# One PSUM bank for attention outputs, three for scores, and a tile's first values product put off by one step

## The chip, the cores and the metric

The kernel runs on the eight cores of one Trainium2 chip as one program. No core waits for another. The metric is device time in microseconds (us) of the slowest core. Each core has TensorE (PE in the rows; its weight loads are PEld), VectorE (DVE), ScalarE (ACT), GpSimd (POOL) and SyncE, whose queue (SPq) issues nearly all transfers. TensorE writes its results into PSUM, which has eight banks of 512 float32 values per partition; VectorE and ScalarE read them from there.

## What is computed

One layer of a hybrid decoder: 2 sequences of 4096 tokens, 2048 wide. Half of the width is attention with 8 heads of 128, the other half a state-space mixer, then an output projection and a gated feed-forward part. The change lies in the attention, where a query sees its own block of 256 keys and the three earlier blocks whose mean key it matches best:

```python
def moba_attention(q, k, v, rel_bias):
    k_mean = jnp.mean(k_blocks, axis=3)
    ...
        gate = jnp.einsum('bhqd,bhnd->bhqn', qc, k_mean).astype(jnp.float32)
        gate = jnp.where(jnp.arange(nb) < blk, gate, -jnp.inf)
        _, sel = lax.top_k(gate, n_sel)
        ...
        p = jax.nn.softmax(logits, axis=-1).astype(v.dtype)
        ...
        return (jnp.einsum('bhqtk,bhqtkd->bhqd', p_sel, v_sel)
                + jnp.einsum('bhqk,bhkd->bhqd', p_own, v_own))
```

## The kernel before

Each core holds one sequence and one quarter of its tokens as queries (1026 with a halo), and computes keys and values for all 4096 positions. The program is a row of stages that end in a meeting of all engines; the attention stage (`heads_pe`, `heads_act`, `heads_dve`, `heads_pool`, `heads_sp`) is the third, and the only one that the change touches.

The stage walks over 8 heads, and in each over 9 tiles of 114 queries. A tile takes 7 or 8 **steps** (the first four tiles of a head 7, the other five 8), each over up to 512 keys: 68 steps a head, 544 in all. Scores are computed for all key blocks, and unselected blocks are weighed down to nothing. Every engine runs the same loop over `k` and issues its own part of it, in a fixed order.

TensorE, at `k`:

1. the scores S(k) into bank `B_S[k % len(B_S)]` (line 1225), after the exponentials of step k-2 have read that bank;
2. the transposed and weighted probabilities T(k-11) (line 1236), up to four small matmuls into one of the two banks `B_T`, after the copies of step k-13 out of that bank;
3. `fill`: a share of the next head's projections (lines 1200, 1205, 1209, 1212), of a gate (1184) or of a modulation row (1190), in the banks `B_J`;
4. the product with the values PV(k-13) (line 1251), up to four matmuls that add into the tile's output bank, `B_O[n % 2]` for tile n. The first one of tile n waits until ScalarE has copied out tile n-2.

The lags are `LAG, LPV = 11, 2`. ScalarE, at `k`: the exponentials `Pb` of step k (line 1273, two of 256 columns), at a tile's last step a small `wsel` (1278); every third step until step 387 a scaling of `wP` (1282), in the last head every fourth step a conversion `wo` (1289); the copy `PT` of step k-11 if that number is even (1296); evictions of projections (`KT` 1307, `q` 1314); and at the step after a tile's last product, as the last thing of that step, the tile's output `osb` (1322). VectorE, at `k`: the block maxima `bneg` of step k (1348), at a tile's last step the bias addition `ssb` (1343) ahead of them, the copy `PT` of odd steps (1365), evictions of values (`Vaug` 1373) and the gate's selection (1376 to 1387), and the reciprocal `rl` of a tile's sum (1400), which the output copy waits for. A semaphore of each engine counts its steps; a wait names the step that it needs.

The numbers of a tile's output: if its last product is issued at TensorE's step K, ScalarE copies it out at the end of its own step K+1, and before the change the next tile's first product stands in TensorE's step K+1 as well, into the other bank.

Of the kernel before, what the change touches and what calls it, by code (L numbers as in the profile page):

```python
# [7 lines left out]
AF = mybir.ActivationFunctionType  # L8
# [13 lines left out]
NQ, TQ, Q0 = 1026, 114, 3070  # L22
# [73 lines left out]
def build_nc():  # L96
# [31 lines left out]
    PS = [nc.alloc_psum_tensor("ps%d" % i, [128, 512], F32) for i in range(8)]  # L128
# [840 lines left out]
    Vv = [v.rearrange("p (t c) -> p t c", c=130) for v in Vaug]  # L969
# [3 lines left out]
    PT = [M.tile("PT%d" % i, 4 * TQ, BF16) for i in range(4)]  # L973
# [5 lines left out]
    osb = [M.tile("osb%d" % i, 128, F32) for i in range(4)]  # L979
# [4 lines left out]
    rl = [M.tile("rl%d" % i, 2, F32) for i in range(2)]  # L984
# [8 lines left out]
    accP = M.tile("accP", 2048, F32)  # L993
    brow = M.tile("brow", 2048, F32)

    B_S, B_T, B_O, B_J = [0, 1], [2, 3], [4, 5], [6, 7]
    LAG, LPV = 11, 2

    NB = [(Q0 + (i + 1) * TQ - 1) // 256 + 1 for i in range(NOWN)]
    NK = [(Q0 + (i + 1) * TQ - 1) // 128 + 1 for i in range(NOWN)]  # L1000

    def pieces(i):
        far = NB[i] - 2
        return [(b, min(2, far - b)) for b in range(0, far, 2)] + [(far, 2)]
# [3 lines left out]
    tiles = [(h, i) for h in range(8) for i in range(NOWN)]  # L1008
    steps = [(h, i, s) for h, i in tiles for s in range(NST[i])]
    where = {x: k for k, x in enumerate(steps)}  # L1010
    NSTEP = len(steps)
# [13 lines left out]
    for h in range(8):  # L1025
        for n, item in enumerate(ITEMS):
            k = n - len(ITEMS) - 1 if h == 0 else (h - 1) * PERHEAD + n * (PERHEAD - 2) // len(ITEMS)
# [6 lines left out]
    def piece_step(n):  # L1034
        return 4 + 3 * n if n < NPC else 7 * PERHEAD + 2 + 2 * (n - NPC)
# [13 lines left out]
    for i in range(len(LATE)):  # L1049
        k = piece_step(32 * i + 31) + 6  # L1050
# [17 lines left out]
    hp, ha, hv, hg = (Marks(nc, "h" + n) for n in "pavg")  # L1068

    def group_emptied(g):  # L1070
        h, kind, c = g
        if kind == "K":
            return ha.at("k", h, c, 1)
        if kind == "Q":
            return ha.at("q", h, c)
        if kind == "V":
            return hv.at("v", h, c)
        if kind == "R":
            return hv.at("r", h, c)
        return hv.at("g", h)  # L1080
# [91 lines left out]
    def heads_pe(pe):  # L1172
        def job(x):
            h, kind, c, j = x
            g = x[:3]
            n = gindex[g]
            ps = PS[B_J[n % 2]]
            if j == 0 and n >= 2:
                pe.wait_ge(*group_emptied(groups[n - 2]))
            if kind == "G":  # L1180
                pe.wait_ge(*ha.at("k", h, 7, 1))
                pe.wait_ge(*ha.at("q", h, 2))
                for i in range(NOWN):
                    mm = pe.matmul(ps[0:TQ, i * 16:(i + 1) * 16], q32[:, i * TQ:(i + 1) * TQ], ksum, start=True, stop=True)
                mm.then_inc(hp.sem, hp.step("J", *g))
                return
            if kind == "R":
                pe.wait_ge(*hg.at("a", h * 32 + 30))
                pe.wait_ge(*hg.at("a", h * 32 + 31))
                pe.matmul(ps[:, :], ones32, accP[:, c * 512:(c + 1) * 512], start=True, stop=True).then_inc(hp.sem, hp.step("J", *g))  # L1190
                return
            tc = c + 5 if kind == "Q" else c
            m = h * 8 + tc
            src = hTbv[m % NHB]
            if kind == "K":
                if j == 0:
                    pe.wait_ge(*hT_in.landed(m))
                    pe.wait_ge(*hg.at("w", h * 3))
                for kc in range(4 * j, 4 * j + 4):
                    mm = pe.matmul(ps[:, :], wqkvv[0][:, kc, :], src[:, kc, :], start=(kc == 0), stop=(kc == 15))  # L1200
            elif kind == "V":
                if c == 0 and j == 0:
                    pe.wait_ge(*hg.at("w", h * 3 + 1))
                for kc in range(16):
                    mm = pe.matmul(ps[:, j * 128:(j + 1) * 128], src[:, kc, j * 128:(j + 1) * 128], wqkvv[1][:, kc, :], start=(kc == 0), stop=(kc == 15))  # L1205
            elif c == 0:
                pe.wait_ge(*hg.at("w", h * 3 + 2))
                for kc in range(16):
                    mm = pe.matmul(ps[:, 0:2], wqkvv[2][:, kc, :], src[:, kc, 510:512], start=(kc == 0), stop=(kc == 15))
            else:  # L1210
                for kc in range(4 * j, 4 * j + 4):
                    mm = pe.matmul(ps[:, :], wqkvv[2][:, kc, :], src[:, kc, :], start=(kc == 0), stop=(kc == 15))  # L1212
            if j == 3 or (kind == "Q" and c == 0):
                mm.then_inc(hp.sem, hp.step("J", *g))

        for k in range(K0, K1):
            if 0 <= k < NSTEP:
                h, i, s = steps[k]
                b, n = pieces(i)[s]
                if s == 0 and i == 0:  # L1220
                    pe.wait_ge(*ha.at("k", h, 7, 1))
                    pe.wait_ge(*hg.at("q16", h))
                if k >= len(B_S):
                    pe.wait_ge(*ha.at("e", *steps[k - len(B_S)]))
                pe.matmul(PS[B_S[k % len(B_S)]][0:TQ, 0:n * 256], q16[h % 2][:, i * TQ:(i + 1) * TQ], KT[h % 2][:, b * 256:(b + n) * 256], start=True, stop=True).then_inc(hp.sem, hp.step("S", h, i, s))  # L1225
            if 0 <= k - LAG < NSTEP:
                h, i, g = steps[k - LAG]
                n = h * NOWN + i
                if g == 0:
                    pe.wait_ge(*hg.at("d", h, i))  # L1230
                if k - LAG >= 2:
                    pe.wait_ge(*turned(k - LAG - 2))
                ps = PS[B_T[(k - LAG) % 2]]
                for c in range(min(4, NK[i] - 4 * g)):
                    kt = 4 * g + c
                    mm = pe.matmul(ps[:, c * TQ:(c + 1) * TQ], Pb[n % 2][0:TQ, kt * 128:(kt + 1) * 128], dgv[n % 2][0:TQ, kt // 2, :], start=True, stop=True)  # L1236
                mm.then_inc(hp.sem, hp.step("T", h, i, g))
            for x in fill.get(k, []):
                job(x)
            if 0 <= k - LAG - LPV < NSTEP:  # L1240
                kk = k - LAG - LPV
                h, i, g = steps[kk]
                n = h * NOWN + i
                pe.wait_ge(*turned(kk))
                if g == 0 and n >= 2:
                    pe.wait_ge(*ha.at("o", *tiles[n - 2]))
                if g == 0 and i == 0:
                    pe.wait_ge(*hv.at("v", h, 7))
                for c in range(min(4, NK[i] - 4 * g)):
                    kt = 4 * g + c  # L1250
                    mm = pe.matmul(PS[B_O[n % 2]][0:TQ, 0:129], PT[kk % 4][:, c * TQ:(c + 1) * TQ], Vv[h % 3][:, kt, 0:129], start=(kt == 0), stop=(kt == NK[i] - 1))  # L1251
                mm.then_inc(hp.sem, hp.step("PV", h, i, g))

    def turned(kk):
        return ha.at("t", kk) if kk % 2 == 0 else hv.at("t", kk)
# [5 lines left out]
    def heads_act(act):  # L1261
        for k in range(K0, K1 + 1):
            if 0 <= k < NSTEP:
                h, i, s = steps[k]
                n = h * NOWN + i
# [13 lines left out]
            n, off = divmod(k - piece_step(0), 3)  # L1279
# [3 lines left out]
            n, off = divmod(k - piece_step(NPC), 2)  # L1283
            n += NPC
            if off == 0 and NPC <= n < NPC + NWO and n % 2 == 0:
                out, g = wo_piece(n)
# [3 lines left out]
            kk = k - LAG  # L1290
# [6 lines left out]
            for x in fill.get(k, []):  # L1297
                h, kind, c, j = x
# [16 lines left out]
            kk = k - LAG - LPV - 1  # L1315
            if 0 <= kk < NSTEP and steps[kk][2] == NST[steps[kk][1]] - 1:
                h, i, g = steps[kk]
                n = h * NOWN + i
                act.wait_ge(*hv.at("l", h, i))
                if n >= 4:  # L1320
                    act.wait_ge(*o_out.landed(n - 4))
                act.activation(out=osb[n % 4][0:TQ, :], in_=PS[B_O[n % 2]][0:TQ, 0:128], func=AF.Copy, scale=rl[n % 2][0:TQ, 0:1]).then_inc(ha.sem, ha.step("o", h, i))

    def heads_dve(dve):
        for i in range(3):
# [2 lines left out]
        for k in range(K0, K1):  # L1328
            if 0 <= k < NSTEP:
                h, i, s = steps[k]  # L1330
                n = h * NOWN + i
# [27 lines left out]
            kk = k - LAG  # L1359
# [6 lines left out]
            for x in fill.get(k, []):  # L1366
                h, kind, c, j = x
# [25 lines left out]
            kk = k - LAG - LPV  # L1393
            if 0 <= kk < NSTEP and steps[kk][2] == NST[steps[kk][1]] - 1:
                h, i, g = steps[kk]
                n = h * NOWN + i
                dve.wait_ge(*hp.at("PV", h, i, g))
                if n >= 2:
                    dve.wait_ge(*ha.at("o", *tiles[n - 2]))
                dve.reciprocal(out=rl[n % 2][0:TQ, 0:1], in_=PS[B_O[n % 2]][0:TQ, 128:129]).then_inc(hv.sem, hv.step("l", h, i))  # L1400

    def heads_pool(pool):
        ev = {}
# [704 lines left out]
```

## Time and profile before

| | |
|---|---|
| median of 3 runs | 3115.99 us (3106.53 to 3185.52) |
| the profiled execution, its own time | 3106.9 us |
| its span on the slowest core (core 4) | 3105.3 us |
| TensorE busy over the span | 2685.6 us, 86% |
| VectorE, ScalarE, GpSimd busy | 56%, 47%, 40% |
| attention stage on core 4, from the first scores | about 940 to 1984 us |

Rows of a timeline read: start, duration, engine, line, operation, out<-in, how many instructions were merged; in square brackets the time that the engine had been idle and who released it. Matmuls overlap in the records: a 114-row by 512-column one is shown as 0.38 to 0.40 us when the next starts 0.21 us after it. What bears on the time is when the next instruction could start.

### The profile page before, as it was taken

To read this page: it belongs to the slowest core of one execution; us is meant where nothing else is said; L and a number is where in the kernel's file an instruction comes from. 1 tells how busy PE (TensorE), PEld (TensorE's weight loads), DVE (VectorE), ACT (ScalarE), POOL (GpSimd) and SP (SyncE) were. 2 spreads that over 40 slices of the span, in tenths; PEclk is the share of its full clock that TensorE was granted. 3 is DMA by queue.
4 is the path that set the end of the run, shared out by engine and by line. 5 is a ranking of instruction groups with operands and counts; after the bars stand their busy time and mean duration, and the time that the engine had idled before them with its cause. 6 is when DMAs were issued, how large, how long until landed. Compare 5 with 4: busy or idle time off the path is not lost.

```text
span 3105.3 us, 61453 instructions; the slowest of 8 cores (3084.3 to 3105.3 us)
## 1 busy us (share of the span) xinstructions
PE 2685.6 (86%) x20607; PEld 1663.1 (54%) x20770; DVE 1747.7 (56%) x2558; ACT 1465.4 (47%) x3002; POOL 1227.4 (40%) x832
## 2 busy tenths in 40 slices
PE   8768888887478898988989984797999999999998
PEld 1134444445356666666666663564666666654443
DVE  0035565667506666666666764586777777751114
ACT  2167886543207787877777665542222222220001
POOL 0131111146406768778776345443222222214320
PEclk9889998998799999999999986798999999999999
DMA  9862243020378787778876426435444444438755
GB/s 318 274 218 94 98 144 114 27 89 28 105 273 286 259 284 248 272 256 279 266 243 240 165 94 193 140 160 187 151 150 149 151 154 155 153 110 275 250 180 214
DMA packets 106058, 578.05 MB, mean 186 GB/s; under 512 B 14184, under 2 KB 22648, under 8 KB 60936
## 3 DMA queue, kind: packets, MB, share of 16 engines
q1 hardware_dynamic: 94296, 536.35, 50.5%
q10 hardware_dynamic: 11456, 37.75, 3.4%
q8 instruction: 176, 2.88, 0.4%
q14 instruction: 130, 1.06, 0.1%
HBM read 525.25 MB, written 48.82 MB: 185 GB/s over the span
## 4 chain that ended last, share of the span: by engine, by line
PE 61%; DVE 11%; DMA 9%; ACT 9%; issue 8%; POOL 2%; ACTq 1%; POOLq 0%; DVEq 0%; SPq 0%
PE ps L1750 20%; PE ps L1833 6%; PE ps L1200 5%; PE ps L464 5%; PE ps L1205 5%; PE ps L1236 3%; PE ps L1681 3%; PE ps L1225 3%; PE ps L1251 3%; PE ps L297 3%; ACT Pb L1273 2%; DVE cv L666 2%; DMA wA<-w_ada 1%; DMA wP<-w_out 1%; PE ps L1212 1%
## 5 line engine op out<-in xcount | busy, mean ns | idle before, releaser
L1750 PE MATMUL ps<-h2T,wu 128*128 128x342 bf16 x4224 | 615.7, 308 | 2.0 <-POOLq L160 2.0
L1750 PEld LDWEIGHTS ps<-h2T,wu 128*128 128x128 bf16 x4224 | 409.0, 97 | 208.6 <-issue 2.2
L1273 ACT ACTIVATE Pb<-ps,bneg 114x256 bf16<-114x256 f32 x912 | 384.8, 481 | 165.5 <-DVE bneg L1348 153.4
L1348 DVE TENSOR_REDUCE bneg<-ps 114x2 f32<-114x512 f32 (+1 forms) x472 | 315.5, 671 | 255.6 <-PE ps L1225 218.1
L1733 POOL CAST wu<-wu 128x2048 bf16<-128x2048 f32 x88 | 166.8, 1896 | 427.1 <-PE ps L1750 420.7
L1760 ACT ACTIVATE ub<-ps 128x342 f32<-128x342 f32 x264 | 120.7, 457 | 455.3 <-PE ps L1750 455.3
L464 PE MATMUL ps<-hT,wx 128*128 128x512 bf16 x1340 | 325.1, 398 | 7.7 <-DVE S L697 2.8
L666 DVE SCALAR_TENSOR_TENSOR cv<-ubuf,sm,cv 128x512 f32<-128x512 f32 x258 | 208.0, 807 | 167.2 <-POOL ubuf L403 128.6
L1449 POOL TENSOR_TENSOR dg<-ident,wsel 114x1824 bf16<-114x1824 bf16 (+3 forms) x72 | 214.9, 2984 | 216.9 <-ACT wsel L1278 199.8
L1426 POOL TENSOR_TENSOR accP<-accP,wP 128x1024 f32<-128x1024 f32 x120 | 281.8, 2354 | 46.0 <-ACT wP L1282 45.0
L1200 PE MATMUL ps<-hTb,wk 128*128 128x512 bf16 x962 | 256.2, 397 | 46.6 <-DMA hTb<-hTd 40.3
L1225 PE MATMUL ps<-KT,q 128*114 128x512 bf16 (+1 forms) x544 | 216.4, 398 | 91.0 <-ACT Pb L1273 78.4
L1205 PE MATMUL ps<-wv,hTb 128*128 128x128 bf16 x4096 | 266.7, 219 | 0.0
L1773 DVE TENSOR_SCALAR cv<-ub,sm 128x1024 f32<-128x1024 f32 x88 | 157.9, 1794 | 160.0 <-ACT ub L1760 159.9
L1236 PE MATMUL ps<-dg,Pb 114*128 114x114 bf16 x2080 | 204.9, 221 | 44.1 <-ACT PT L1296 33.0
L1205 PEld LDWEIGHTS ps<-wv,hTb 128*128 128x128 bf16 x4096 | 238.7, 98 | 4.5 <-issue 0.3
L1833 PE MATMUL ps<-wd,aT 128*128 128x512 bf16 x1034 | 229.4, 381 | 11.8 <-DVEq L160 6.3
L1776 DVE SCALAR_TENSOR_TENSOR cv<-ub,sm,cv 128x1024 f32<-128x1024 f32 x176 | 227.5, 1292 | 18.7 <-DVE cv L1773 0.5
L464 PEld LDWEIGHTS ps<-hT,wx 128*128 128x128 bf16 x1376 | 137.3, 102 | 165.5 <-issue 35.0
L1251 PE MATMUL ps<-Vaug,PT 128*114 128x129 bf16 x2080 | 222.6, 230 | 0.3 <-DVE PT L1365 0.2
L1236 PEld LDWEIGHTS ps<-dg,Pb 114*128 114x128 bf16 x2080 | 153.4, 101 | 126.0 <-issue 88.4
L1251 PEld LDWEIGHTS ps<-Vaug,PT 128*114 128x114 bf16 x2080 | 189.1, 140 | 52.8 <-issue 5.8
(202 smaller groups left out, 3919.0 us busy)
## 6 DMA issues: line engine op xcount, KB each, us to landing
hTb<-hTd SPq DMA_DIRECT2D x64, 2048.0 KB, 12.0
wu<-w_up SPq DMA_DIRECT2D x88, 1024.0 KB, 4.7
wP<-w_ada SPq DMA_DIRECT2D x128, 512.0 KB, 8.4
wd<-w_down SPq DMA_DIRECT2D x44, 1024.0 KB, 6.0
wA<-w_ada SPq DMA_DIRECT2D x32, 1024.0 KB, 16.7
xt<-xl SPq DMA_DIRECT2D x32, 1024.0 KB, 6.4
wst<-w_qkv SPq DMA_DIRECT2D x24, 1024.0 KB, 10.6
bt<-btiles SPq DMA_DIRECT2D x72, 228.0 KB
```

The costliest lines, as they stand in the source:

```text
L464: mm = pe.matmul(PS[B_M[n % 2]][:, :], wxv[W_AT[u]][:, kc, :], hTv[tc % 2][:, kc, :], start=(kc == 0), stop=(kc == 15))
L666: dve.scalar_tensor_tensor(out=cv[n % 2], in0=ub[:, 4 - jj:516 - jj], scalar=cw_ssm[:, ct * 4 + 3 - jj:ct * 4 + 4 - jj], in1=cv[n % 2], op ...
L1200: mm = pe.matmul(ps[:, :], wqkvv[0][:, kc, :], src[:, kc, :], start=(kc == 0), stop=(kc == 15))
L1205: mm = pe.matmul(ps[:, j * 128:(j + 1) * 128], src[:, kc, j * 128:(j + 1) * 128], wqkvv[1][:, kc, :], start=(kc == 0), stop=(kc == 15))
L1225: pe.matmul(PS[B_S[k % len(B_S)]][0:TQ, 0:n * 256], q16[h % 2][:, i * TQ:(i + 1) * TQ], KT[h % 2][:, b * 256:(b + n) * 256], start=True, s ...
L1236: mm = pe.matmul(ps[:, c * TQ:(c + 1) * TQ], Pb[n % 2][0:TQ, kt * 128:(kt + 1) * 128], dgv[n % 2][0:TQ, kt // 2, :], start=True, stop=True)
L1251: mm = pe.matmul(PS[B_O[n % 2]][0:TQ, 0:129], PT[kk % 4][:, c * TQ:(c + 1) * TQ], Vv[h % 3][:, kt, 0:129], start=(kt == 0), stop=(kt == NK ...
L1273: act.activation(out=Pb[n % 2][0:TQ, (b + j) * 256:(b + j + 1) * 256], in_=src[0:TQ, j * 256:(j + 1) * 256], func=AF.Exp, bias=bneg[n % 3] ...
L1348: dve.tensor_reduce(out=bneg[n % 3][0:TQ, bs], in_=src[0:TQ, 0:nb * 256].rearrange("p (b t) -> p b t", b=nb), axis=AX.X, op=ALU.max, negat ...
L1426: pool.tensor_tensor(out=accP[:, half], in0=accP[:, half], in1=wP[n % NWP], op=ALU.add).then_inc(hg.sem, hg.step("a", n))
L1750: mm = pe.matmul(PS[m % 8][:, 0:342], wv[:, kc, :], h2Tv[:, kc, part * 342:(part + 1) * 342], start=(kc == 0), stop=(kc == 15))
L1833: mm = pe.matmul(PS[tok][:, :], aTv[:, ct, tok * 128:(tok + 1) * 128], wd16[n % ND16][:, ct % 4 * 512:(ct % 4 + 1) * 512], start=(ct == 0) ...
```

## The change

The eight banks are dealt out anew: scores get a third bank, attention outputs keep one. S(k) now waits for the exponentials of step k-3. The first product of tile n waits for the output copy of tile n-1. The product of a tile's first step is not issued in its own place but one step later, ahead of the second step's product, so one step of TensorE has no product and the next has two. VectorE's and ScalarE's queues keep their order and only read other banks.

```diff
-    B_S, B_T, B_O, B_J = [0, 1], [2, 3], [4, 5], [6, 7]
+    B_S, B_T, B_O, B_J = [0, 1, 5], [2, 3], 4, [6, 7]
     LAG, LPV = 11, 2
...
-            if 0 <= k - LAG - LPV < NSTEP:
-                kk = k - LAG - LPV
+            for kk in summed_at(k):
                 h, i, g = steps[kk]
                 n = h * NOWN + i
                 pe.wait_ge(*turned(kk))
-                if g == 0 and n >= 2:
-                    pe.wait_ge(*ha.at("o", *tiles[n - 2]))
+                if g == 0 and n >= 1:
+                    pe.wait_ge(*ha.at("o", *tiles[n - 1]))
...
-                    mm = pe.matmul(PS[B_O[n % 2]][0:TQ, 0:129], PT[kk % 4][:, c * TQ:(c + 1) * TQ], Vv[h % 3][:, kt, 0:129], start=(kt == 0), stop=(kt == NK[i] - 1))
+                    mm = pe.matmul(PS[B_O][0:TQ, 0:129], PT[kk % 4][:, c * TQ:(c + 1) * TQ], Vv[h % 3][:, kt, 0:129], start=(kt == 0), stop=(kt == NK[i] - 1))
                 mm.then_inc(hp.sem, hp.step("PV", h, i, g))
+
+    def summed_at(k):
+        kk = k - LAG - LPV
+        if not 0 <= kk < NSTEP or steps[kk][2] == 0:
+            return []
+        return [kk - 1, kk] if steps[kk][2] == 1 else [kk]
```

The output copy and the reciprocal name the one bank in the same way.

TensorE's queue at the first boundary between two tiles, before. The first row is the last product of tile 0 (step K = 19), the fifth the first product of tile 1; `ps0` to `ps7` are the banks, `KT` rows are scores, `dg` rows the transposes, `wv` and `wk` rows projections.

```order
L1251 MATMUL ps4<-Vaug0_153,PT2_165 114x129
L1225 MATMUL ps0<-KT0_152,q160_156 114x512
L1236 MATMUL ps3<-dg1_168,Pb1_162 128x114 x4
L1205 MATMUL ps7<-wv16_150,hTb1_145 128x128 x16
L1251 MATMUL ps5<-Vaug0_153,PT3_166 114x129 x4
L1225 MATMUL ps1<-KT0_152,q160_156 114x512
L1236 MATMUL ps2<-dg1_168,Pb1_162 128x114 x4
L1200 MATMUL ps6<-hTb2_146,wk16_149 128x512 x4
L1251 MATMUL ps5<-Vaug0_153,PT0_163 114x129 x4
L1225 MATMUL ps0<-KT0_152,q160_156 114x512
```

The same place in the kernel after the change:

```order
L1250 MATMUL ps4<-Vaug0_153,PT2_165 114x129
L1225 MATMUL ps5<-KT0_152,q160_156 114x512
L1236 MATMUL ps3<-dg1_168,Pb1_162 128x114 x4
L1205 MATMUL ps7<-wv16_150,hTb1_145 128x128 x16
L1225 MATMUL ps0<-KT0_152,q160_156 114x512
L1236 MATMUL ps2<-dg1_168,Pb1_162 128x114 x4
L1200 MATMUL ps6<-hTb2_146,wk16_149 128x512 x4
L1250 MATMUL ps4<-Vaug0_153,PT3_166 114x129 x4
L1250 MATMUL ps4<-Vaug0_153,PT0_163 114x129 x4
L1225 MATMUL ps1<-KT0_152,q160_156 114x512
```

The first product of tile 1 has moved from step K+1 to the end of step K+2 and writes `ps4`, the bank that the last product of tile 0 has just filled; the scores walk over `ps5`, `ps0`, `ps1`.

ScalarE's queue at the same place, after the change, from its step K up to the output copy of tile 0 (`osb`). It has the same rows before, apart from the scores' bank numbers.

```order
L1278 ACTIVATE Pb0_161<-ps1,bneg2_180 114x256 [waits hv,hp]
L1278 ACTIVATE Pb0_161<-ps1,bneg2_180 114x256
L1287 ACTIVATE wP1_196<-wP1_196,sc_silu_46 128x1024 [waits wp_in1]
L1301 ACTIVATE PT0_163<-ps2 128x456 [waits hp]
L1278 ACTIVATE Pb0_161<-ssb0_172,bneg2_180 114x256 [waits hv,hp]
L1278 ACTIVATE Pb0_161<-ssb0_172,bneg2_180 114x256
L1283 ACTIVATE wsel0_185<-tsel0_181,tmx0_183 114x14 [waits hv,hg]
L1327 ACTIVATE osb0_174<-ps4,rl0_187 114x128 [waits hv]
```

Nothing moves in this queue: the output copy still stands behind the exponentials of step K+1.

## Rows read from the trace of the kernel before

**Rows 1.** Windows: stretch, duration, busy us (instructions) per engine, PE clock, DMA.
```profile
940.00:1840.00 900.00, 816.33 (x8942) 596.06 (x9009) 600.64 (x1127) 680.40 (x1654) 610.79 (x279) 0.98 0.71 242
1840.00:1984.00 144.00, 81.64 (x666) 60.85 (x666) 79.51 (x150) 91.32 (x207) 87.47 (x35) 0.71 0.55 163
```

**Rows 2.** Waits of TensorE, 940 to 1840: total us, times, longest.
```profile
PE ps L1236 <- ACT PT L1296: 29.4, 56, 1.9
PE ps L1225 <- ACT Pb L1273: 26.1, 33, 2.5
```

**Rows 3.** Waits of all engines, 1840 to 1984 (the last head).
```profile
PE ps L1225 <- ACT Pb L1273: 52.3, 25, 11.3
...
ACT wo L1289 <- DMA wP<-w_out: 28.0, 3, 11.0
```

**Rows 4.** Groups, 940 to 1970: busy us, mean ns, idle before and releasers.
```profile
L1273 ACT ACTIVATE Pb<-ps,bneg 114x256 bf16<-114x256 f32 x912 | 384.8, 481 | 165.5 <-DVE bneg L1348 153.4 <-PE ps L1251 6.0 <-PE ps L1200 1.1
L1348 DVE TENSOR_REDUCE bneg<-ps 114x2 f32<-114x512 f32 (+1 forms) x472 | 315.5, 671 | 255.6 <-PE ps L1225 218.1 <-PE ps L1236 36.1 <-PE ps L1251 0.4
...
L1282 ACT ACTIVATE wP<-wP,sc_silu 128x1024 f32<-128x1024 f32 x128 | 147.1, 1149 | 1.2 <-DMA wP<-w_ada 1.2
L1296 ACT ACTIVATE PT<-ps 128x456 bf16<-128x456 f32 (+2 forms) x266 | 144.4, 543 | 0.0
...
L1322 ACT ACTIVATE osb<-ps,rl 114x128 f32<-114x128 f32 x70 | 26.2, 375 | 0.0
```

**Rows 5.** Timeline at the boundary behind tile (head 3, tile 3).
```profile
1404.98 0.38 PE L1225 MATMUL ps<-KT,q 128*114 128x512 bf16 x1
...
1406.53 0.84 ACT L1273 ACTIVATE Pb<-ps,bneg 114x256 bf16<-114x256 f32 x2
1406.53 0.27 PE L1225 MATMUL ps<-KT,q 128*114 128x256 bf16 x1
...
1407.24 0.56 ACT L1296 ACTIVATE PT<-ps 128x456 bf16<-128x456 f32 x1
...
1407.67 0.39 ACT L1322 ACTIVATE osb<-ps,rl 114x128 f32<-114x128 f32 x1
1407.74 0.40 PE L1251 MATMUL ps<-Vaug,PT 128*114 128x129 bf16 x4
...
1407.97 0.38 PE L1225 MATMUL ps<-KT,q 128*114 128x512 bf16 x1
```

**Rows 6.** Timeline at the boundary behind (head 4, tile 6).
```profile
1583.69 0.40 PE L1251 MATMUL ps<-Vaug,PT 128*114 128x129 bf16 x4
...
1583.81 1.15 ACT L1282 ACTIVATE wP<-wP,sc_silu 128x1024 f32<-128x1024 f32 x1
1584.06 0.40 PE L1225 MATMUL ps<-KT,q 128*114 128x512 bf16 x1
...
1584.85 0.55 ACT L1296 ACTIVATE PT<-ps 128x456 bf16<-128x456 f32 x1
...
1585.28 0.61 ACT L1314 ACTIVATE q<-ps 128x512 f32<-128x512 f32 x1
1585.54 0.36 PE L1236 MATMUL ps<-dg,Pb 114*128 114x114 bf16 x4 [1.08 <-ACT PT L1296]
...
1585.76 0.38 ACT L1322 ACTIVATE osb<-ps,rl 114x128 f32<-114x128 f32 x1
```

**Rows 7.** Timeline at the boundary behind (head 4, tile 7).
```profile
1603.31 0.48 ACT L1322 ACTIVATE osb<-ps,rl 114x128 f32<-114x128 f32 x1
...
1604.78 0.40 PE L1251 MATMUL ps<-Vaug,PT 128*114 128x129 bf16 x4
```

**Rows 8.** Timeline, the first and the last of the 71 boundaries.
```profile
976.21 0.35 ACT L1322 ACTIVATE osb<-ps,rl 114x128 f32<-114x128 f32 x1
976.61 0.40 PE L1251 MATMUL ps<-Vaug,PT 128*114 128x129 bf16 x4
...
1978.59 0.36 ACT L1322 ACTIVATE osb<-ps,rl 114x128 f32<-114x128 f32 x1
1978.60 0.64 PE L1251 MATMUL ps<-Vaug,PT 128*114 128x129 bf16 x4
```

More of the change, by code:

```diff
@@ L1321, in heads_act @@
                     act.wait_ge(*o_out.landed(n - 4))
-                act.activation(out=osb[n % 4][0:TQ, :], in_=PS[B_O[n % 2]][0:TQ, 0:128], func=AF.Copy, scale=rl[n % 2][0:TQ, 0:1]).then_inc(ha.sem, ha.step("o", h, i))
+                act.activation(out=osb[n % 4][0:TQ, :], in_=PS[B_O][0:TQ, 0:128], func=AF.Copy, scale=rl[n % 2][0:TQ, 0:1]).then_inc(ha.sem, ha.step("o", h, i))
     def heads_dve(dve):
@@ L1399, in heads_dve @@
                     dve.wait_ge(*ha.at("o", *tiles[n - 2]))
-                dve.reciprocal(out=rl[n % 2][0:TQ, 0:1], in_=PS[B_O[n % 2]][0:TQ, 128:129]).then_inc(hv.sem, hv.step("l", h, i))
+                dve.reciprocal(out=rl[n % 2][0:TQ, 0:1], in_=PS[B_O][0:TQ, 128:129]).then_inc(hv.sem, hv.step("l", h, i))
     def heads_pool(pool):
```

## The prediction, as put on record before the changed kernel ran

> **What bounds the stage now.** Only the attention stage changes, so I read it alone. The windows view comes first [rows 1]. From 940 to 1840 us (seven heads, with the next head's projections filling the steps) TensorE is busy 816 of 900 us, ScalarE 680, VectorE 601: TensorE is the bound, and 84 us of the stretch are its gaps. From 1840 to 1984 us the last head has no projections to fill with. TensorE is busy 82 of 144 us there, at a mean clock of 0.71, so part of the time at 1.2 GHz.
>
> Then the waits of TensorE [rows 2]. In the first seven heads it waits 26.1 us, in 33 places, for the exponentials that free a score bank, and 29.4 us in 56 places ahead of the transposes, for ScalarE's copy `PT`. The third bank aims at the first sum only. In the last head the wait for the exponentials is 52.3 us, but in the same stretch ScalarE stands 28.0 us, in three places, for a `w_out` transfer [rows 3]; its exponentials and TensorE's scores are queued behind that, and no bank brings the transfer sooner. So 52.3 - 28.0 = 24.3 us is what a bank can work on there, 26.1 + 24.3 = 50.4 us in all.
>
> The groups [rows 4] show what the two other engines do with their time: ScalarE is idle 165.5 us ahead of exponentials and VectorE 255.6 us ahead of its maxima, mostly for each other and for TensorE's scores. They are late in bursts, not short of time. A `wP` scaling costs 1.15 us, a `PT` copy 0.54, two exponentials 0.84 where they are merged in a timeline.
>
> **The change, part by part.**
>
> *The new wait.* Let K be the step of a tile's last product. Before, the next tile's first product asked for a copy that was a whole tile old, which cost nothing. Now it stands at the end of TensorE's step K+2 and asks for `osb`, the last thing in ScalarE's step K+1. The cost can be read from the trace of before at each of the 71 boundaries: the end of `osb`, plus the time from a release to the first matmul behind it, less the start of the product at K+2. That lag is 0.14 us: a `PT` copy ends at 1584.85 + 0.55 = 1585.40, and the transpose that waited for it starts at 1585.54 [rows 6].
>
> - An ordinary boundary [rows 5]: `osb` ends at 1407.67 + 0.39 = 1408.06, so the product could start at 1408.20 instead of 1407.74. Wait 0.46 us. The scores of step K+1 began at 1404.98 and 1406.53 is step K+2, so TensorE goes 1.55 us a step and is nearly two steps on when ScalarE has done one with a `wP` and a `PT` in it.
> - A loaded boundary [rows 6]: `wP`, `PT`, `q` and then `osb` until 1586.14. The product started at 1583.69 and could start at 1586.28. Wait 2.59 us.
> - One that costs nothing [rows 7]: 1603.79 + 0.14 is 0.85 us ahead of 1604.78.
> - The first is 0.09 and the last 0.49 us [rows 8].
>
> Done so for all 71: in the first seven heads (62 boundaries) 51 waits are positive and add up to 48.5 us; in the last head all 9 are, and add up to 21.4 us, of which 9.4 are one boundary that stands beside a transfer's wait.
>
> *The product that was moved.* Step K+1 has no product, so TensorE comes 0.23 us sooner to K+2 (1407.74 to the next scores at 1407.97 [rows 5]), and does that work behind the wait instead. Where the wait binds this adds 0.23 us: 51 x 0.23 = 12 us, 60 us in all for seven heads.
>
> *What absorbs it.* TensorE already stood idle close behind many boundaries, for the same ScalarE step. At the loaded one it waited 1.08 us ahead of the transposes of K+3 [rows 6]; once `osb` is done so is that copy. Taking off, boundary by boundary, the idle time of before that follows within step K+3 leaves 52 us; that of K+4 as well leaves 42. Which is right depends on the scores: S(K+3) was issued ahead of that idle and is now behind the wait, so in the 8-step tiles, where K+3 is the tile's last step with `ssb` ahead of its maxima, the chain scores, maxima, exponentials starts later than TensorE's own loss says, and some of the absorbed time returns. I take 47. Where TensorE was idle between K+1 and K+2 anyway the product's 0.23 us is not gained and so not lost; about 3 us. Seven heads: **+44 us**. The last head has more idle time right behind: of its 23 us 20 remain by the first count and 10 by the second. Nine of them are the transfer's, which TensorE waits for in any case, so I take **+10 us**.
>
> *The third score bank.* It lets S(k) go when e(k-3) is done. But in each step the next thing in TensorE's queue is T(k-11), which waits for the copy of step k-13, and for odd k that is ScalarE's, behind its exponentials of k-2. For these steps the bank only moves the stall one instruction on, and saves the scores' 0.21 us. For even k the stall goes, and meets the next step's transposes: if e(k-2) is x late, ScalarE needs 0.84 + 0.54 us more to free T(k-10), TensorE gets there 1.55 + 0.2 us later, so some 0.35 us of each stall vanish and the rest moves. Of the 26.1 us about 10 stand close behind a boundary and are counted as absorbed. Of the other 16 I take half, **-8 us**; the bounds are 0 and -26. In the last head, of 24.3 us some are likewise counted; I take **-9 us**, with bounds 0 and -24.
>
> *What costs nothing.* `summed_at` adds no instruction. The `PT` buffers are a ring of four: a copy waits for the product four steps older, which now runs at worst at step K+2, and the copy that asks for it stands at K+3 behind transposes of K+3, so it is never late. SyncE's queue keeps its order; output transfers start when `osb` is done, which does not get later by more than TensorE does. If that cover went, each place would cost under one step, 1.55 us.
>
> *Sum.* 44 + 10 - 8 - 9 = **+37 us** on the profiled execution's 3106.9 us: 3144 us. That execution is 9 us (0.3%) under the median shown, so against 3116 the forecast is +0.9%.
>
> *A rule against the change.* The row says that a single output bank leaves TensorE 0.46 us short at an ordinary boundary and 2.59 at a loaded one [rows 5, 6]. The Trainium skill, in "Perfetto Trace Analysis", section "Matmuls", says that independent matmul groups should rotate through different PSUM banks so that the eviction of one overlaps the next group's matmuls. Taken alone it would have each tile wait for its whole eviction, and would take no notice of the 11 boundaries of [rows 7]'s kind. The same sentence speaks for a third score bank.
>
> **The rivals.**
>
> *A. The wait is not absorbed and nothing is given back: slower by over 2%.* All of 60 + 23 us is paid and the bank brings nothing: 3107 + 83 = 3190. Or 52 + 20 = 72 is paid and the clock falls. TensorE held 0.98 with 84 us of gaps in 900 [rows 1], but 0.71 where it was idle for over 40%; with 130 us of gaps each 0.01 of clock costs 816/98, about 8 us. For: the last head shows that short stalls in a row can go with the lower clock. Against: gaps of up to 2.5 us are already in the first stretch at 0.98 [rows 2], and some idle time does stand right behind the wait. It decides from about 62 us on.
>
> *B. Faster: the third bank gives back more than the wait takes.* If TensorE's waits for exponentials go altogether (-50) and scores that come earlier also make `osb` earlier, by VectorE's and ScalarE's 218 and 153 us of waiting [rows 4], the sum turns negative when the mean wait at a boundary falls below 50/71 = 0.7 us. The mean read above is 70/71 = 1.0 us. With a mean of 0.3 us: -50 + 21 = 3078 us. Against: scores are early only where TensorE was stalled on them; in the ordinary steps TensorE is the bound and issues them no sooner. And what delays `osb` is ScalarE's own work.
>
> *C. No change to speak of, within 15 us.* The second count of absorption holds (42 and 10, less 3) and the bank takes half of its 50: 49 - 25 = +24, and -10 more if the earlier scores smooth the bursts. 3107 to 3122.
>
> **How the numbers follow.** The likeliest, with +20 to +60, has 0.62. A has 0.17 (over 2%), C 0.15, B 0.06, of which 0.03 is over 2%. Within 2%, about what a measurement of this kernel can tell from no change, are the likeliest, C and half of B: 0.80. The range reaches from 3108 (C's lower end) to 3182 (A's lower part), which leaves out B and the upper part of A, somewhat under 2 in 10.
>
> **What would show it.** In the trace of the changed kernel I expect: TensorE's idle time ahead of the values product, none now, to be 45 to 75 us, released by `osb`, in about 60 places; the wait for exponentials to fall from 26 + 52 to under 20 + 40; the wait ahead of the transposes to stay or grow, since the stall moves there; ScalarE's and VectorE's busy time the same; the stretch of the first seven heads longer by 25 to 50 us and the last head within 10 us of its 144. The forecast is wrong if the idle time at the product is small (ScalarE ahead, B), if the clock of the first seven heads falls under 0.95 (A), or if the stall at the transposes vanishes too.

## The result and the profile after

The changed kernel takes 3150 us (median of 5 runs, lowest 3140.17), against 3113 us for the kernel before beside it: ratio 1.0109, 95% interval 1.0081 to 1.0138. That is 34 us more (25 to 43), where 37 us were forecast. (Some executions of most kernels here, the one before among them, ran up to 10% longer, with the cores of one die at a lower granted clock; the ratios leave them out, so a median can stand above the times that its ratio compares.)

First the page of the changed kernel, busy time by engine over the span of its slowest core:

```profile
span 3143.9 us, 61616 instructions; the slowest of 8 cores (3120.9 to 3143.9 us)
PE 2700.3 (86%) x20770; PEld 1662.2 (53%) x20770; DVE 1740.3 (55%) x2558; ACT 1464.0 (47%) x3002; POOL 1226.2 (39%) x832
```

No engine has more work: ScalarE has 1464.0 us for 1465.4. TensorE's 2700.3 us for 2685.6 come with 163 more matmul records, which the trace of before lacks; the weight loads, complete in both, are 1662.2 us for 1663.1. Next the windows view, the two stretches of the attention stage as they now lie (columns as in [rows 1]):

```profile
937.00:1868.00 931.00, 816.32 (x8990) 592.08 (x8990) 596.07 (x1116) 678.42 (x1650) 609.71 (x279) 0.97 0.68 234
1868.00:2019.00 151.00, 83.02 (x690) 63.19 (x689) 81.03 (x162) 92.33 (x211) 89.22 (x35) 0.66 0.54 160
```

The first seven heads take 931 us where they took 899 (900.00 in [rows 1], which cuts at round numbers), with TensorE busy 816 us in both: 32 us more idle time. From the first scores to the last head's, that holds on all eight cores: 897 to 901 us before, 929 to 934 after. The last head is 4 us longer, 148 us for 144 in the mean of the cores (the window above is core 2, the one that takes longest there).

TensorE's waits, first seven heads and last head (total us, times, longest), to be read beside [rows 2, 3]:

```profile
PE ps L1250 <- ACT osb L1327: 48.3, 46, 2.7
PE ps L1236 <- ACT PT L1301: 35.4, 57, 2.0
PE ps L1236 <- ACT q L1319: 8.8, 7, 2.0
PE ps L1236 <- DVE PT L1370: 8.1, 6, 3.0
PE ps L1225 <- ACT Pb L1278: 2.8, 2, 2.3
```

```profile
PE ps L1236 <- ACT PT L1301: 34.6, 17, 11.1
PE ps L1250 <- ACT osb L1327: 18.8, 9, 8.3
PE ps L1236 <- DVE PT L1370: 4.9, 1, 4.9
```

Three things stand here. The values product waits for the output copy, 48.3 us in 46 places and 18.8 us in 9. The wait for the exponentials has all but gone (26.1 + 52.3 us to 2.8). And the wait ahead of the transposes has taken its place: for `PT` alone it was 29.4 us in seven heads and 3.6 in the last, and is now 35.4 and 34.6, besides 22 us behind VectorE's copy and `q`. The stall went one instruction down the queue.

The two boundaries of [rows 5] and [rows 6] in the timeline of the changed kernel. First the ordinary one, behind tile (3, 3):

```profile
1420.00 0.83 ACT L1278 ACTIVATE Pb<-ps,bneg 114x256 bf16<-114x256 f32 x2
...
1420.08 1.06 PE L1205 MATMUL ps<-wv,hTb 128*128 128x128 bf16 x16
...
1420.71 0.56 ACT L1301 ACTIVATE PT<-ps 128x456 bf16<-128x456 f32 x1
1421.14 0.39 ACT L1327 ACTIVATE osb<-ps,rl 114x128 f32<-114x128 f32 x1
...
1421.67 0.65 PE L1250 MATMUL ps<-Vaug,PT 128*114 128x129 bf16 x8 [0.54 <-ACT osb L1327]
1422.16 0.38 PE L1225 MATMUL ps<-KT,q 128*114 128x512 bf16 x1
```

and the loaded one, behind tile (4, 6):

```profile
1602.44 0.37 PE L1236 MATMUL ps<-dg,Pb 114*128 114x114 bf16 x4
...
1602.99 1.15 ACT L1287 ACTIVATE wP<-wP,sc_silu 128x1024 f32<-128x1024 f32 x1
...
1604.03 0.55 ACT L1301 ACTIVATE PT<-ps 128x456 bf16<-128x456 f32 x1
1604.46 0.60 ACT L1319 ACTIVATE q<-ps 128x512 f32<-128x512 f32 x1
1604.94 0.38 ACT L1327 ACTIVATE osb<-ps,rl 114x128 f32<-114x128 f32 x1
...
1605.47 0.65 PE L1250 MATMUL ps<-Vaug,PT 128*114 128x129 bf16 x8 [2.66 <-ACT osb L1327]
1605.96 0.38 PE L1225 MATMUL ps<-KT,q 128*114 128x512 bf16 x1
...
1606.58 0.69 DVE L1348 TENSOR_TENSOR ssb<-ps,bt 114x512 f32<-114x512 f32 x1 [2.63 <-PE ps L1236]
```

`x8` is the double product. TensorE's idle time ahead of it is shown as 0.54 and 2.66 us, where 0.46 and 2.59 were read out of the trace of before; both are released by `osb`. The two pairs don't measure the same thing. The idle time that is shown begins at the recorded end of the matmul ahead, which lies after the moment at which the next could start. In the kernel before, the same instructions and the product behind them stand so at the two boundaries, with no wait between them:

```profile
1406.85 1.06 PE L1205 MATMUL ps<-wv,hTb 128*128 128x128 bf16 x16
...
1407.74 0.40 PE L1251 MATMUL ps<-Vaug,PT 128*114 128x129 bf16 x4
...
1583.49 0.37 PE L1236 MATMUL ps<-dg,Pb 114*128 114x114 bf16 x4
...
1583.69 0.40 PE L1251 MATMUL ps<-Vaug,PT 128*114 128x129 bf16 x4
```

The first product starts 0.89 us after the projection's start, though that one is recorded as 1.06 us long. So in the changed kernel it could have started at 1420.08 + 0.89 = 1420.97 and starts at 1421.67: it really waits 0.70 us, which is the 0.46 plus the 0.23 us by which TensorE comes sooner without a product in step K+1. At the loaded boundary the transposes ahead start at 1602.44, and the next could start 0.20 us later (1583.49 to 1583.69). That is a wait of 2.83 us, or 2.59 + 0.23.

In the second boundary VectorE stands 2.63 us before it can read the tile's last scores. The row names the transposes as the releaser; those and the scores ahead of them are queued behind the wait.

### The profile page after: what moved, and what is told of

Read it like the earlier page. It is cut to its first block, busy times and chain, and to the rows that moved or that the text cites. A ratio compares the mean times of both kernels' runs of the same rounds, so it can differ in the third digit from the quotient of the medians.

```text
span 3143.9 us, 61616 instructions; the slowest of 8 cores (3120.9 to 3143.9 us)
## 1 busy us (share of the span) xinstructions
PE 2700.3 (86%) x20770; PEld 1662.2 (53%) x20770; DVE 1740.3 (55%) x2558; ACT 1464.0 (47%) x3002; POOL 1226.2 (39%) x832
## 3 DMA queue, kind: packets, MB, share of 16 engines
q14 instruction: 130, 1.06, 0.1%
## 4 chain that ended last, share of the span: by engine, by line
PE 59%; DVE 10%; ACT 9%; DMA 9%; issue 8%; POOL 2%; ACTq 1%; POOLq 0%; DVEq 0%; SPq 0%
PE ps L1755 20%; PE ps L1838 6%; PE ps L1200 6%; PE ps L464 5%; PE ps L1205 4%; PE ps L1250 3%; PE ps L1236 3%; PE ps L1225 3%; PE ps L297 3%; PE ps L1686 2%; DVE cv L666 2%; ACT Pb L1278 2%; ACT PT L1301 2%; DMA wA<-w_ada 1%; DMA wP<-w_out 1%
## 5 line engine op out<-in xcount | busy, mean ns | idle before, releaser
L1278 ACT ACTIVATE Pb<-ps,bneg 114x256 bf16<-114x256 f32 x912 | 384.2, 481 | 171.2 <-DVE bneg L1353 151.9
L1200 PE MATMUL ps<-hTb,wk 128*128 128x512 bf16 x1024 | 273.8, 401 | 40.2 <-DMA hTb<-hTd 39.5
L1250 PE MATMUL ps<-Vaug,PT 128*114 128x129 bf16 x2080 | 215.3, 233 | 71.5 <-ACT osb L1327 67.1
```

What stands on the lines that cost most here:

```text
L1250: mm = pe.matmul(PS[B_O][0:TQ, 0:129], PT[kk % 4][:, c * TQ:(c + 1) * TQ], Vv[h % 3][:, kt, 0:129], start=(kt == 0), stop=(kt == NK[i] - 1))
L1278: act.activation(out=Pb[n % 2][0:TQ, (b + j) * 256:(b + j + 1) * 256], in_=src[0:TQ, j * 256:(j + 1) * 256], func=AF.Exp, bias=bneg[n % 3] ...
```

## Experiments

The theory: the loss is the wait of a tile's first product for the output copy, some 50 us, because that copy stands last in ScalarE's step; the third score bank gives a little back, because the transposes behind the scores wait for the same step of ScalarE. The rivals: the double product itself upsets the steps; the bank gives nothing, or all; the stall is ScalarE's backlog, and would show anywhere. Every ratio is to the kernel before, run on the same chip, with its 95% interval. The experiments used three chips, so where two ratios from different chips are subtracted it is taken that a ratio carries over; one kernel that was run on two of them gave 0.983 and 0.981.

### One part at a time

**Two score banks, the rest as changed.**

```diff
-    B_S, B_T, B_O, B_J = [0, 1, 5], [2, 3], 4, [6, 7]
+    B_S, B_T, B_O, B_J = [0, 1], [2, 3], 4, [6, 7]
```

> The changed kernel with two score banks instead of three; the single output bank and the put-off first product stay. Main theory (the wait of the values product for the output copy costs about 54 us, the third score bank gives back about 17): 17 us slower than the changed kernel, so about 3107 + 34 + 17 = 3158 us, ratio to the kernel before 1.016; in the trace the wait for the exponentials is back at some 50 us and the wait for osb stays at 55 to 70 us. Rival 1 (the third bank brings nothing, since the transposes wait for the same ScalarE step): 3141 us, ratio 1.011, the same as the changed kernel. Rival 2 (the bank brings all of its 50 us): 3190 us, ratio 1.027.

Measured: 1.0142 (1.0122 to 1.0162), +44 us. TensorE's waits over the whole stage:

```profile
PE ps L1250 <- ACT osb L1327: 68.7, 56, 8.1
PE ps L1225 <- ACT Pb L1278: 56.2, 46, 10.0
PE ps L1236 <- ACT PT L1301: 24.3, 44, 2.0
```

The waits are as the theory had them, the time is 7 us less than it gave (+44 for 34 + 17). The third bank is then worth 44 - 34 = 10 us in the changed kernel, and with the two intervals anything from nothing to 20. In the two profiled executions the attention stage is 8 us shorter with it (1079 for 1087 us, mean of the eight cores). That it brings all of its 50 us is out; that it brings nothing isn't.

**Only the put-off.** The kernel before with `summed_at`, two output banks and the wait two tiles back. Written as an edit of the changed kernel (the product, the output copy and the reciprocal name `B_O[n % 2]` again):

```diff
-    B_S, B_T, B_O, B_J = [0, 1, 5], [2, 3], 4, [6, 7]
+    B_S, B_T, B_O, B_J = [0, 1], [2, 3], [4, 5], [6, 7]
...
-                if g == 0 and n >= 1:
-                    pe.wait_ge(*ha.at("o", *tiles[n - 1]))
+                if g == 0 and n >= 2:
+                    pe.wait_ge(*ha.at("o", *tiles[n - 2]))
```

> The kernel before with only the put-off of a tile's first product: two score banks, two output banks, and the wait for the output copy two tiles back. Main theory (the loss is the wait for the output copy, the moved product costs nothing by itself): within 5 us of the kernel before, ratio 0.999 to 1.002, no idle time at the values product. Rival (two products in one step and none in another upset the step's rhythm, each of 72 tiles losing 0.3 us or more): 20 to 34 us slower, ratio 1.006 to 1.011, with the idle time ahead of scores and transposes longer by as much.

Measured: 0.9979 (0.9965 to 0.9993), 6 us faster. TensorE's waits over the whole stage, with none for `osb` ahead of the product:

```profile
PE ps L1225 <- ACT Pb L1278: 75.5, 59, 11.3
PE ps L1236 <- ACT PT L1301: 33.5, 60, 2.7
```

The double product costs nothing, so that rival falls. Between this kernel and the one above lies nothing but the single output bank and its wait: 1.0142 - 0.9979 = 1.63%, 51 us (43 to 58). Why the put-off gains a little I did not find out; its waits are those of before.

**No put-off.** The changed kernel with every product in its own step:

```diff
-        if not 0 <= kk < NSTEP or steps[kk][2] == 0:
-            return []
-        return [kk - 1, kk] if steps[kk][2] == 1 else [kk]
+        return [kk] if 0 <= kk < NSTEP else []
```

> The changed kernel with every product in its own step again: one output bank, three score banks, and a tile's first product asks for osb at the end of TensorE's step K+1 instead of K+2. Main theory (the loss is how far TensorE's queue is ahead of the end of ScalarE's step K+1): the wait begins one step of 1.55 us earlier, less 0.23 us, at all 71 boundaries, +1.3 us x 71 = 92 us on top of the changed kernel, about 3235 us, ratio 1.04; the wait for osb goes from 67 to 140 to 170 us. Rival (a stall that long lets ScalarE and VectorE catch up, and most of it is found again at the transposes): ratio 1.015 to 1.025.

Measured: 1.0484 (1.0466 to 1.0501), +150 us. The wait:

```profile
PE ps L1250 <- ACT osb L1325: 156.2, 70, 9.2
PE ps L1236 <- ACT PT L1299: 63.7, 72, 8.6
```

The wait grew by 89 us, from 67.1, in the range given, and none of it was found again at the transposes, which wait 6 us less. The time grew by 117 us, 25 more than expected. That part isn't in these two waits but in TensorE's clock. The windows view of the first seven heads (columns as in [rows 1]):

```profile
937.00:1978.00 1041.00, 855.16 (x8924) 626.82 (x8995) 587.04 (x1118) 685.15 (x1654) 610.25 (x279) 0.93 0.61 210
```

TensorE is idle for 186 us of these heads, for 115 in the changed kernel, and its granted clock is 0.93 for 0.97: the same matmuls take 855 us instead of 816. So of the 110 us that the seven heads are longer, 71 are idle time and 39 a slower TensorE. The expectation had the first part alone. The put-off is what makes the single bank bearable while the copy stands last.

### The copy moved to the front of ScalarE's step

`osb` needs only VectorE's reciprocal of step K. The block that issues it is moved, as it stands, from the end of ScalarE's loop body to its top:

```diff
     def heads_act(act):
         for k in range(K0, K1 + 1):
+            kk = k - LAG - LPV - 1
+            if 0 <= kk < NSTEP and steps[kk][2] == NST[steps[kk][1]] - 1:
+                h, i, g = steps[kk]
+                n = h * NOWN + i
+                act.wait_ge(*hv.at("l", h, i))
+                if n >= 4:
+                    act.wait_ge(*o_out.landed(n - 4))
+                act.activation(out=osb[n % 4][0:TQ, :], in_=PS[B_O][0:TQ, 0:128], ...
             if 0 <= k < NSTEP:
```

> The changed kernel with the output copy osb as the first thing of ScalarE's step K+1 instead of its last; it then waits only for VectorE's reciprocal of step K. Main theory: the wait of the values product (67 us over the stage in the changed kernel) falls under 10 us; what stays is the third bank's gain, so 3107 - 10 to - 20 = about 3092 us, ratio 0.995. Rival 1 (the stall is ScalarE's backlog and only moves to the transposes): the wait for osb is gone, the one for PT grows by most of it, and the time stays above the kernel before, 3120 to 3140 us, ratio 1.005 to 1.010. Rival 2 (an earlier copy holds up the exponentials, since it waits for TensorE's last product): ScalarE shows a new idle time ahead of osb of 20 us or more and the time is no better than 3130 us.

Measured: 0.9951 (0.9932 to 0.9971), 15 us faster than before and 49 us faster than the changed kernel.

```profile
PE ps L1236 <- ACT PT L1309: 99.9, 97, 10.3
PE ps L1236 <- DVE PT L1370: 12.5, 10, 4.9
PE ps L1225 <- POOL q L1459: 8.9, 5, 2.4
```

The wait for `osb` is gone from the list, and the copy's own idle time is 6.6 us in ScalarE's group:

```profile
L1275 ACT ACTIVATE osb<-ps,rl 114x128 f32<-114x128 f32 x72 | 27.9, 388 | 6.6 <-DVE rl L1405 6.6
```

So the single bank costs time only with the instruction that empties it in the last place. Of the 67 us of waiting, 30 turned up again ahead of the transposes (70.0 to 99.9), which rival 1 foresaw; yet the time went down by about as much as the wait's cost, 49 us for 51. What the copy's place does where there are two output banks was not run.

**The same with two score banks** (the one-line diff above):

> As the kernel with the output copy first in ScalarE's step, but with two score banks: the single output bank and the put-off stay, without their wait. Main theory: with neither the wait nor the third bank the time is that of the kernel before, 3107 us, ratio 0.998 to 1.003, and the difference to the three-bank version (10 to 20 us) is what the third bank brings where TensorE is not held up by the output copy. Rival (the third bank brings nothing anywhere): the same time as the three-bank version. Rival (the early copy is a gain of its own): 10 us or more below the kernel before.

Measured: 0.9965 (0.9948 to 0.9982), 11 us faster than before. 6 of them are the put-off's, by the run above. The third score bank is worth 0.14%, 4 us, and the intervals overlap (12 us at most): where TensorE isn't held up by the output copy, the third bank brings hardly anything either, while its 67 us of waiting for exponentials are gone:

```profile
PE ps L1225 <- ACT Pb L1286: 67.2, 58, 7.7
PE ps L1236 <- ACT PT L1309: 32.8, 59, 2.5
```

67.2 + 32.8 = 100.0 us with two banks, 99.9 us for `PT` with three. Nothing of the waiting went away: with three banks the transposes wait another 12.5 us for VectorE's copy and 7.8 for `q`, with two 0.4 and 3.7.

### What the third bank waits for

If the transposes hold back what the third bank frees, then either a third bank for them, or the copy `PT` ahead of the exponentials, has to show it.

**The free bank to the transposes**, `osb` first as above (both copies `PT` read `B_T[kk % 3]` too):

```diff
-    B_S, B_T, B_O, B_J = [0, 1, 5], [2, 3], 4, [6, 7]
+    B_S, B_T, B_O, B_J = [0, 1], [2, 3, 5], 4, [6, 7]
...
-                if k - LAG >= 2:
-                    pe.wait_ge(*turned(k - LAG - 2))
-                ps = PS[B_T[(k - LAG) % 2]]
+                if k - LAG >= 3:
+                    pe.wait_ge(*turned(k - LAG - 3))
+                ps = PS[B_T[(k - LAG) % 3]]
```

> The version with osb first in ScalarE's step, with the bank that the single output bank set free given to the transposes instead of the scores: two score banks, three transpose banks. Theory (whichever of the two waits has two banks only keeps the stall, since both ask for ScalarE's step k-2): the wait ahead of transposes falls under 15 us, the one ahead of scores stays at 65 to 100 us, the time is that of two banks each, ratio 0.994 to 0.998. Rival (transposes are the place to help): ratio 0.990 or less.

Measured: 0.9914 (0.9896 to 0.9931), 27 us faster than before, between the two expectations.

```profile
PE ps L1225 <- ACT Pb L1286: 79.9, 91, 8.7
```

The transposes' wait for `PT` is gone and the scores wait 79.9 us, both as expected, but together that is 20 us less than the 100.0 of two banks each. The bank is worth 16 us here (0.9965 to 0.9914, 8 to 24 with the intervals) against 4 us with the scores. My expectation that either bank only keeps the stall was wrong. A reading that fits, and that no run tests by itself: of two waits for the same step of ScalarE, the transposes' is for the later instruction; taking it away leaves the earlier one, and taking the scores' away leaves the later.

**Both copies first.** `PT` of step k-11 moved ahead of the exponentials of step k, on top of `osb` first; three score banks:

```diff
+            kk = k - LAG
+            if 0 <= kk < NSTEP and kk % 2 == 0:
+                act.wait_ge(*hp.at("T", *steps[kk]))
+                if kk >= 4:
+                    act.wait_ge(*hp.at("PV", *steps[kk - 4]))
+                W = turn_cols(kk)
+                act.activation(out=PT[kk % 4][:, 0:W], in_=PS[B_T[kk % 2]][:, 0:W], ...
             if 0 <= k < NSTEP:
                 h, i, s = steps[k]
```

(and the same lines taken out behind the `wo` conversion.)

> The kernel with osb first in ScalarE's step, and with ScalarE's copy PT of step k-11 ahead of the exponentials of step k too. In the version with osb first, TensorE waits 100 us ahead of the transposes for PT, which stands behind two exponentials (0.84 us) and at times a wP scaling (1.15 us). Theory A (the third score bank's gain is held up by that order): the wait falls under 40 us and the time by 30 us or more, about 3065 us, ratio 0.985. Theory B (the stall is ScalarE's and VectorE's chain from scores to exponentials, and whoever is last shows it): the wait only moves to the scores, maxima or the weighted identity dg, the time stays within 10 us of 3096, ratio 0.993 to 0.998.

Measured: two times, 3055.5 and 3055.7 us, too few for an interval. The same kernel once more, on another chip:

> The version with both of ScalarE's PSUM copies (osb and PT) ahead of the exponentials, three score banks, one output bank and the put-off product, once more, for an interval of its own (the first time gave two undisturbed times of 3055.5 and 3055.7 us). Theory A, which that result speaks for: 3052 to 3060 us, ratio 0.982 to 0.985. Rival (those two were chance): 3070 us or more, ratio above 0.988.

Measured: 0.9814 (0.9797 to 0.9831), median 3050 us, a little under the range expected, 58 us faster than before and 91 us faster than the changed kernel. TensorE's waits in that second run:

```profile
PE ps L1236 <- ACT PT L1282: 31.3, 20, 8.7
PE ps L1236 <- DVE PT L1370: 22.6, 19, 5.4
PE ps L1236 <- POOL dg L1454: 15.7, 12, 3.0
PE ps L1225 <- POOL q L1459: 12.8, 6, 3.2
```

The wait for ScalarE's `PT` fell from 99.9 to 31.3 us, in 20 places for 97. About half of that turned up elsewhere, as theory B had it: VectorE's copy holds the transposes 22.6 us for 12.5, the identity `dg` 15.7 for 4.4, exponentials 11.0 for 1.9. But the time fell by 1.37%, 43 us, which is theory A's.

**`PT` first in the kernel before** (two score banks, two output banks):

> The kernel before (two score banks, two output banks) with only ScalarE's copy PT ahead of the exponentials of its step. Theory A (with two score banks the scores wait for exponentials anyway, so the order of the copy gains nothing without the third bank, and delays the exponentials by 0.54 us in every second step): the wait ahead of transposes falls from 33 us under 15, the one ahead of scores grows from 75 us by as much, the time is within 10 us of before, ratio 0.997 to 1.003. Rival (the copy's order alone is the gain): ratio 0.990 or less, and the version with three score banks is no better than this one.

Measured: 0.9954 (0.9941 to 0.9968), 14 us faster, a little outside the expectation.

```profile
PE ps L1225 <- ACT Pb L1280: 101.0, 95, 10.3
```

The transposes no longer wait for `PT`, and the scores wait 101.0 us for exponentials instead of about 75. So putting `PT` first is worth 14 us with two score banks and 43 us with three (0.9951 to 0.9814). The third bank alone was worth 4 to 10. All parts together, the early output copy and the put-off among them, bring 58.

**Both copies first, but the free bank to the transposes:**

> Both copies first, one output bank, put-off product, but two score banks and three transpose banks. If the copies' order is what TensorE's transposes waited for, the third transpose bank has nothing left to do here, the scores are short of a bank (they wait for exponentials that now stand behind the copy) and the time is 3080 to 3095 us, ratio 0.991 to 0.996. Rival (the transposes' bank is worth as much as the scores'): 3065 us or less, ratio 0.987 or less.

Measured: 0.9941 (0.9921 to 0.996), as the first expectation had it.

```profile
PE ps L1225 <- ACT Pb L1293: 95.0, 94, 8.3
```

With `PT` first the bank is worth 1.27%, 39 us (31 to 47), more with the scores than with the transposes; with `PT` behind the exponentials it was worth 11 us more with the transposes (0.9914 for 0.9951). What this order does with two banks for each was not run, so 39 us is not the bank's worth against no bank.

**Both copies first, no put-off:**

> Both copies first, three score banks and one output bank, with every product in its own step (no put-off). The wait for osb then runs against the end of TensorE's step K+1, with the copy done at the start of ScalarE's step K+1. Main theory: TensorE reaches it some 1.3 us after the last product of the tile, and the reciprocal (0.17 us) and the copy (0.39 us) behind that product fit unless ScalarE is still in its step K; a wait of 0.2 to 0.6 us at about half of the 71 boundaries, 10 to 25 us, ratio 0.986 to 0.991. Rival (the put-off is not needed once the copy is first): the same time as with it, ratio 0.982 to 0.985.

Measured: 0.9899 (0.9883 to 0.9914). The wait is

```profile
PE ps L1250 <- ACT osb L1273: 34.2, 35, 5.0
```

in half of the 71 places, as expected, and somewhat longer in sum (10 to 25 us were expected). With the copy first, the put-off is still worth 0.85%, 26 us.

## Why the prediction was right, and where it wasn't

The sum was +37 us; the runs give +34. (Set against the median of 3116 us, the prediction's 3144 us made +0.9%; 37 us are 1.2% of the profiled execution's 3107, and 1.09% was measured.) The mechanism was right. That the numbers lie 3 us apart is in part luck: the wait was put 3 us too high, the put-off's own gain of 6 us was left out, and the third bank was given some 7 us too much. Point by point:

- **The new wait**, read out of the trace of before at each boundary: 48.5 us in 51 places and 21.4 in 9; found 48.3 in 46 and 18.8 in 9. That the sums agree so closely is chance: by its own terms the prediction had 60 and 23 us of waiting there, with the moved product's 0.23 us at each place, and the idle time that a trace shows is some 0.17 us short of the real wait at each, as the two boundaries above show. What holds is the reading of single boundaries, 0.46 + 0.23 for 0.70 and 2.59 + 0.23 for 2.83. It worked because the change moves nothing in ScalarE's queue, so the end of `osb` against TensorE's place could be read off.
- **What remains of it** after what is absorbed: 44 + 10 = 54 us for the wait with the moved product. The runs with and without the single bank, both with two score banks and the put-off, differ by 51 us (43 to 58). So part of the wait is absorbed, as argued; which of the two counts of it is right, 54 or rival C's 49, this doesn't tell.
- **The put-off alone** was in the sum at nothing where there is no wait. It gains 6 us (2 to 11) by itself, and why stays open.
- **The third score bank** is the step that was most likely mis-sized: "-8" and "-9", 17 us of 50. It measured 10 us in the changed kernel, by an interval that reaches from nothing to about 20 and so doesn't exclude 17, and 4 us without the output wait, where 12 is the most. The mechanism, that the stall moves one instruction on to the transposes, was right, and it went further than I took it to: not half but all of the waiting moved (67.2 + 32.8 to 99.9 us, and more behind VectorE's copy). I had the wait for exponentials at "under 20 + 40"; it was 2.8 us. No sign was found of the 0.35 us of each stall that were to vanish by arithmetic.
- In the last head I had +1 us; it was +4, at a clock of 0.66 (core 2) for 0.71 (core 4).
- **Rival A** (slower by over 2%) needed all of the wait paid, or a lower clock in the first seven heads; the clock stayed at 0.97. Its mechanism exists, though: without the put-off the clock there was 0.93, and that cost 39 us. **Rival B** needed early scores to make `osb` early; ScalarE's idle time ahead of exponentials didn't shrink (153.4 to 151.9 us behind VectorE). **Rival C** was too low by 10 us or more. Its own sum, +24, gives 3131 us and not the 3107 to 3122 that it names; only with its further -10 does it come there.
- **The rule on rotating banks** (the Trainium skill, "Perfetto Trace Analysis", section "Matmuls") is borne out by the changed kernel: giving up the rotation cost 51 us. With the copy first it no longer costs anything that shows: a single output bank with two score banks and the put-off ran at 0.9965, rotating output banks with the same put-off and the copy last at 0.9979. Rotating banks with the copy first were not run. The fastest kernel here, 0.9814, has a single output bank.

## What to carry to other kernels

When a buffer is taken away, look not only at how long its eviction takes (0.39 us here) but at where the evicting instruction stands in its engine's queue, and move it to the first place where its inputs are ready: that turned +34 us into -15. When one is added, look at the next wait in the same queue; if it asks for a later instruction of the same step, the buffer only moves the stall, and the order of that other engine has to change with it. Here the new order alone brought 14 us, the bank alone 4 to 10, and the order on top of the bank 43. And when long idle time is put into TensorE's queue, look at the granted clock too: 0.93 for 0.97 made 855 us of 816.

## What the runs showed that I hadn't expected

The worth of one PSUM bank depends on who is given it and on the order in which ScalarE empties the banks. With `PT` behind the exponentials it brought 4 us to the scores and 16 to the transposes; with `PT` first the scores were the better place, by 39 us. And moving a stall by one instruction took nothing off it: with two score banks TensorE waited 100.0 us in 117 places for exponentials and `PT`, with three 99.9 us in 97 places for `PT` alone, and longer for VectorE's copy, in a time that was only 4 us shorter.
